# Two indirect gathers change places in GpSimd's loop of a hybrid decoder layer

**Profile.** The page is one execution under the profiler, slowest core; times in us unless marked ns, Lnnn a source line. Parts: engine busy times, 40 slices in busy tenths (PEclk is TensorE's granted clock), DMA queues, the critical chain, the costliest instruction groups (busy, mean ns, idle before and its releaser), DMA issues.

```text
span 2499.6 us, 30796 instructions
## 1 busy us (share of the span) xinstructions
PE 1689.3 (68%) x10383; PEld 1172.3 (47%) x10383; DVE 1546.0 (62%) x3892; ACT 477.3 (19%) x1388; POOL 1211.6 (48%) x1096
## 2 busy tenths in 40 slices
PE   7899966676998998767998899933323333333333
PEld 7799965512886776645776676700000000000000
DVE  5634188877478438887667766367667557567440
ACT  3344233100243123321233301100000000000000
POOL 0000001154334544434445555587777777777763
PEclk8999988656998999888999999956555556556667
DMA  6387756299999998956999999999999999999996
GB/s 234 130 271 253 237 166 197 77 332 345 393 363 354 409 382 323 346 185 245 398 351 353 363 391 400 388 345 360 373 362 355 369 356 364 363 379 357 372 390 223
DMA packets 218028, 803.00 MB, mean 321 GB/s; under 512 B 25328, under 2 KB 25584, under 8 KB 214672
## 3 DMA queue, kind: packets, MB, share of 16 engines
q0 software_dynamic: 156672, 570.49, 61.5%
q1 hardware_dynamic: 57312, 219.39, 24.1%
q10 hardware_dynamic: 3888, 11.15, 1.6%
HBM read 779.88 MB, written 12.14 MB: 317 GB/s over the span
## 4 chain that ended last, share of the span: by engine, by line
PE 14%; DMA 13%; issue 11%; POOL 10%; DVE 9%; ACT 1%; POOLq 0%; DVEq 0%
DMA s_exr<-in_u,s_gidx 8%; PE ps L446 7%; DMA s_exr<-in_v,s_gidxT 5%; POOL s_exr L1166 5%; POOL s_exr L1178 5%; PE ps L729 4%; DVE s_exr L1512 3%; PE ps L429 1%; PE ps L501 0%; PE ps L554 0%; DVE s_tk_eq L1490 0%; DVE s_tk_eq L1486 0%; DVE s_tk_sel L1492 0%; PE ps L452 0%; PE ps L739 0%
## 5 line engine op out<-in xcount | busy, mean ns | idle before, releaser
L1166 POOL DMA_INDIRECT s_exr<-in_u,s_gidx x544 | 584.5, 1074 | 985.7 <-DVE s_act_z L1512 470.4
L1512 DVE CUSTOM_DVE_ANT_0 s_exr<-s_exr,s_tbg 128x1024 f32<-128x1024 f32 x544 | 659.1, 1222 | 400.6 <-DMA s_exr<-in_u,s_gidx 394.8
L729 PE MATMUL ps<-s_exr,s_zb 128*32 128x512 f32 x2176 | 395.3, 860 | 550.6 <-DMA s_exr<-in_v,s_gidxT 550.6
L1178 POOL DMA_INDIRECT s_exr<-in_v,s_gidxT x544 | 623.2, 1146 | 280.9 <-issue 166.8
L446 PE MATMUL ps<-s_hnr,s_wr 128*128 128x128 f32 (+2 forms) x4224 | 712.8, 328 | 62.8 <-ACT s_hist_p L866 39.3
L446 PEld LDWEIGHTS ps<-s_hnr,s_wr 128*128 128x128 f32 x4224 | 643.1, 197 | 142.7 <-issue 88.8
L729 PEld LDWEIGHTS ps<-s_exr,s_zb 128*32 128x32 f32 x2176 | 79.5, 138 | 824.8 <-issue 824.0
L1223 DVE SCALAR_TENSOR_TENSOR s_scr<-s_scr,s_par 128x128 f32<-128x128 f32 (+2 forms) x288 | 122.9, 427 | 10.2
L429 PE MATMUL ps<-s_xr,s_wr 128*128 128x128 f32 (+2 forms) x768 | 126.4, 322 | 0.6 <-issue 0.3
L429 PEld LDWEIGHTS ps<-s_xr,s_wr 128*128 128x128 f32 x768 | 113.6, 192 | 19.7 <-issue 12.3
L995 ACT ACTIVATE s_tk_e<-s_tk_fv,s_tk_nm 128x16 f32<-128x16 f32 x34 | 10.5, 308 | 489.3 <-DVE s_tk_nm L1479 489.3
(11 more groups left out here) (260 smaller groups left out, 1866.8 us busy)
## 6 DMA issues: line engine op xcount, KB each, us to landing
s_wr<-in_wstream SPq DMA_DIRECT2D x360, 512.0 KB, 6.7
s_exr<-in_u,s_gidx POOLq DMA_INDIRECT x544, 6.7
s_exr<-in_v,s_gidxT POOLq DMA_INDIRECT x544, 6.9
s_tbg<-s_h2e ACTq DMA_DIRECT2D x36, 128.0 KB, 7.2
s_xr<-in_sample_h_in SPq DMA_DIRECT2D x4, 1024.0 KB, 8.1
s_scr<-in_sample_h_in SPq DMA_DIRECT2D x4, 1024.0 KB, 7.5
out_sample_h_out<-s_xr SPq DMA_DIRECT2D x4, 1024.0 KB, 6.7
out_sample_h_out<-s_scr SPq DMA_DIRECT2D x4, 1024.0 KB, 8.2
```

The costliest lines, as they stand in the source:

```text
L729: last = pe.matmul(ps[GT * c:GT * (c + 1), V_BANK + h, :], ZB[:, i % 2, 31 * t + 31:31 * t + 63], vring[(i * GT + t) % VRING][:, 512 * h:5 ...
L1166: pool.indirect_dma_start(uring[n % URING], None, a["u"], bass.IndirectOffsetOnAxis(ap=gidx[:, i % 2, s:s + 1], axis=0)).then_inc(u_in[n % ...
L1178: pool.indirect_dma_start(vring[n % VRING], None, a["v"], bass.IndirectOffsetOnAxis(ap=gidxT[:, i % 3, t:t + 1], axis=0)).then_inc(v_in[n ...
L1512: dve.tensor_tensor_reduce(out=u, in0=u, in1=tbg[:, i % 2, :], scale=1.0, scalar=0.0, op0=ALU.mult, op1=ALU.add, accum_out=act_z[:, i % 2, ...
```

**Timings so far.**

- median of 3 runs: 2485.21 us (2481.98 to 2495.45)
- profiled execution: 2501.42 us, span 2499.6 us
- TensorE matmul busy: 1689.3 us (68%)
- VectorE busy: 1546.0 us (62%)
- GpSimd busy: 1211.6 us (48%)
- ScalarE busy: 477.3 us (19%)
- gathers (software DMA queue): 570.49 MB of 803.00 MB, 61.5% of the DMA engines' span
- 544 u gathers, GpSimd busy: 584.5 us, mean 1074 ns, idle before them 985.7 us
- 544 v gathers, GpSimd busy: 623.2 us, mean 1146 ns, idle before them 280.9 us

**Reference program.**

```python
def block(tb):                       # tb: tokens after the second norm, 1024 wide
    q = (tb @ w_q).reshape(blk, PEER_HEADS, 2, PEER_HALF)        # 8 heads
    s = jnp.einsum('thsk,hsnk->thsn', q, sub_keys)
    sv, si = lax.top_k(s, PEER_TOPK)                             # 16 of 128, twice
    cand = sv[:, :, 0, :, None] + sv[:, :, 1, None, :]
    cand_idx = si[:, :, 0, :, None] * PEER_NKEYS + si[:, :, 1, None, :]
    fv, fi = lax.top_k(cand.reshape(...), PEER_TOPK)             # 16 of 256
    idx = jnp.take_along_axis(cand_idx.reshape(...), fi, axis=-1)
    g = jax.nn.softmax(fv, axis=-1)
    act = jax.nn.gelu(jnp.einsum('thkd,td->thk', u_emb[idx], tb))
    return jnp.einsum('thk,thkd->td', g * act, v_emb[idx])
```

**Patch.** Within each step GpSimd issues the u gather of the next group first and then the v gather of the group in work. The waits of each gather, the rings, the semaphores and all other engines' programs stay as they are.

```diff
             for i in range(NGR):
                 for t in range(GT):
-                    gather_v(i, t)
                     if i + 1 < NGR:
                         gather_u(i + 1, t)
+                    gather_v(i, t)
```

**Forecast.** It took transfers as the limit from 1400 to 2400 us, and GpSimd's waits as holding DMA below that from 400 to 1400 us. The sum 2485.2 + 0 + 0 + 1.3 gave about 2486.5 us, range 2462 to 2514 us.

**After the run.** New time over old: 1.0062, so slower.

The changed kernel takes 2515.16 us (median of 27 runs, 2498.19 to 2526.49), the kernel before on the same chips 2498.95 us (27 runs, 2481.98 to 2515.27). The ratio is 1.0062, 95% interval 1.0044 to 1.0079: slower by 0.6%, some 16 us. The profiled execution took 2520.17 us with a span of 2518.4 us, 18.8 us more than the span of before.

What follows compares the result with a forecast made beforehand.

Steps and rivals of the forecast that it cites:

- I take these as equal: Between 400 and 1400 us, v held behind VectorE's lateness and u freed from TensorE's cancel: 0 us, at most some 16 us either way.
- No loss while the transfers are the limit: From 1400 to 2400 us, DMA share 0.98 to 1.00, same two gathers and rhythm per step in either order: 0 us.
- The end of the last group: In group 15 the last v row leaves 1.3 us later, TensorE waits for it, and the rest moves by about 1.3 us.
- The strongest way to a slower kernel: Dense stage: TensorE stops for v; a third of 67 VectorE waits cost 1.2 us each, 27 us, about 2512 us.
- The base: Time of the kernel before from which the forecast sum starts, 2485.2 us.

**Why the prediction was wrong.**

It forecast 2486.5 us, no change, in a range up to 2514 us; the kernel takes 2515.16 us and is 0.62% slower than before.

**The main cause.** TensorE waits, while the dense work runs, for v rows that come too late. In each step the v gather now stands behind the u gather on GpSimd, and u waits for VectorE to free a buffer. TensorE does its v products and its dense matmuls in one fixed order, so when v is late, its dense work behind them is late too. TensorE's wait for v grew from 10.6 to 26.6 us between 560 and 1600 us, and the dot products of that time ended up 10.5 us late at 1582 us. Five runs show that this is the cause: with u first in the dense groups alone the kernel was slower by 0.40% (0.18 to 0.62%), against 0.22% (0.02 to 0.42%) with u first in the later groups alone; with v held back by one more step the wait was 71.5 us and the kernel slower by 2.46%; and with the changed order kept but TensorE reading v one slot later the wait was 4.4 us and the time that of before (1.0001, 0.998 to 1.0022), as it also was for the order of before with the same later read (1.0001, 0.9978 to 1.0024).

**Step that failed: "I take these as equal".** The prediction knew both sides: v held back behind VectorE, u freed from behind TensorE. It took each as worth one gather, set them off against each other and put the dense stage at 0, with at most 16 us either way. They are not alike. First, v is not late by one gather but by the whole wait that now stands ahead of it: the v row that had left at 941.11 us left at 962.38 us, 21.3 us later, of which some 7 us are the lag that the kernel already had. Second, only one side was worth time. VectorE's wait for u did fall, from 109.5 to 84.0 us between 560 and 1600 us, and single dot products began up to 2.9 us early. But VectorE only met its next wait for the others sooner. At its reciprocal (L1198), which follows an activation of ScalarE on TensorE's sums (L844), it was, before and after:

```profile
923.43 1.75 DVE L1198 RECIPROCAL s_scr<-s_scr 128x256 f32<-128x256 f32 x1 [6.50 <-ACT s_scr L844]
```

```profile
928.88 1.75 DVE L1198 RECIPROCAL s_scr<-s_scr 128x256 f32<-128x256 f32 x1 [13.11 <-ACT s_scr L844]
```

Its wait doubled, and it came out 5.4 us late, as late as TensorE's v products of that time (5.4 us at 885 us, 5.5 us at 905 us). TensorE got back only a part of its 16.0 us: its waits at L446 for ScalarE (L866) fell from 10.3 to 5.1 us, and from 562 to 1597 us it lost 11.7 us. In the kernel with v held back further VectorE waited least for u, 60.1 us, and it was the slowest of all. The waits that sum up largest on GpSimd (267.7 us for VectorE) say only how often v can be caught; the size of the loss follows TensorE's own wait for v, a small row that the prediction did not use.

**No loss while the transfers are the limit: right from 1690 us on, wrong from 1400 us.** The prediction put the loss at 0 from 1400 us on, because the DMA share was 0.98 to 1.00. From 2000 to 2400 us the rate was 368 and is 370 GB/s, and the lag of the dot products moved by a few us without a trend from 1687 to 2388 us. But between 1404 and 1687 us, where the dense work was still running, the lag rose from 7.7 to 14.6 us, and from 1400 to 1700 us the rate fell from 380 to 369 GB/s. With u first in the dense groups alone the lag rose there from 3.9 to 8.6 us; with v first there it went from -0.6 to -0.2 us. A DMA share near 1 did not make the order free while TensorE had other work to lose.

**The end of the last group: right in kind, too small.** The prediction counted one gather, 1.3 us, for the last v row leaving later. But v went from 1.3 us ahead of the u row beside it (2418.83 and 2420.14 us) to 1.2 us behind it (2434.95 and 2433.71 us), so against the dot products it lost 2.5 us, a whole step. From the start of the last dot product to the end the kernel took 71.6 us and now takes 76.8. Of these 5.2 us, 1.3 us pass until the first v product of the last group, 2.2 us more in its v products (50.6 us from first to last before, 52.7 us now), and the remaining 1.7 us lie behind the last v product, in two pairs of short matmuls on a slower clock. This last piece may be chance: behind the last v product the two kernels with the change in one half of the groups took the same 13.1 us, whichever order they ended with. With u first in the late groups alone the kernel was slower by 0.22% (0.02 to 0.42%) and took 75.8 us from its last dot product on. So the term of 1.3 us should have been 2.5 us, if not the 5 us of the traces. That the extra 2.2 us in the v products come from the order, and not from chance in a single profile, was not tried apart; four profiles with u ahead of v at the end (76.8, 75.8, 75.3, and 76.9 us with v held back a step more) against three with v first (71.6, 69.1, 69.9 us) make it likely.

**The strongest way to a slower kernel was the one that came true.** The prediction named, as what could make it wrong, TensorE's program stopping for v: a third of GpSimd's 67 waits for VectorE at one gather of 1.2 us each, 27 us. The traces show ten waits instead of three between 560 and 1600 us, which together came to 16.0 us more: fewer waits than it counted, and longer ones. The mechanism was right and the size within a factor of two; it was given a chance of 0.24 for any slowing by over 0.5%, too little.

**The base.** The prediction's range, 2462 to 2514 us, also stood on a median of three runs, 2485.21 us; 27 runs of the same kernel gave 2498.95 us. The range in relation to before, up to 1.2% slower, holds the measured 0.62%; in microseconds it ended 1.2 us short.

The Trainium skill, page "DMA: Bandwidth & Descriptors", section "Anatomy of one DMA — SWDGE (gpsimd) path", says that "DMA engines do not wait on semaphores", the wait being done by the issuing sequencer before dispatch. The trace agrees: the v gather after a u gather that had waited 12.32 us for VectorE was issued 1.24 us behind it, though the v products that freed its buffer had ended 24 us before.

**What to carry to other kernels.**

When two streams of gathers share one in-order queue, the one placed second also inherits the first one's buffer wait. Put first the one whose reader has other critical work behind it in its own program, and measure this by that reader's wait for the stream in the stage in question, not by the queue's waits. If the order has to change, moving the read one place later in the reader's program gives the slack back: here this took the loss from 0.62% to 0.01% (-0.2 to +0.22%).

**What the runs showed of the hardware.**

The issue-to-landing time of a 512 KB gather depends on what else is under way: the v row issued at 849.00 us in the kernel before landed at 865.83 us, 16.8 us later, that issued at 962.38 us in the kernel after in 6.2 us; the medians after are 7.0 us for u and 7.1 us for v. The page "DMA: Bandwidth & Descriptors" of the Trainium skill, section "Anatomy of one DMA — SWDGE (gpsimd) path", fits one transfer issued by GpSimd by 2.0 us plus the bytes over 436e3 per us, an estimate of 3.2 us for 512 KB; no gather of the kernel before landed in under 4.1 us, so here the measurement, not the fit, says how far ahead a row must be asked for.

The pairs of short matmuls at the very end took 1.05 and 1.02 us in the kernel before, with a granted clock of 0.82 from 2484 to 2494 us, and 1.91 and 1.89 us in the kernel after, with 0.50 (the lower level of 1.2 GHz) from 2501 to 2511 us. Ahead of them TensorE had run bursts of 16 matmuls in either kernel, the last four with 1.9 to 6.7 us of idle time before each in the kernel before and 1.4 to 7.4 us in the kernel after; what set the level is not shown.
